# Page loads of the block compression issued by GpSimd instead of SyncE, in a two-layer hybrid decoder step

**Profile.** The page is one execution under the profiler, slowest core; times in us unless marked ns, Lnnn a source line. Parts: engine busy times, 40 slices in busy tenths (PEclk is TensorE's granted clock), DMA queues, the critical chain, the costliest instruction groups (busy, mean ns, idle before and its releaser), DMA issues. The chain is left out here.

```text
span 1649.5 us, 23120 instructions
## 1 busy us (share of the span) xinstructions
PE 1415.7 (86%) x9048; PEld 1159.5 (70%) x9048; DVE 801.4 (49%) x1294; ACT 612.0 (37%) x1152; POOL 137.2 (8%) x122
## 2 busy tenths in 40 slices
PE   4799899799999869996168998989999997799952
PEld 4698666799997756664156976659999976566631
DVE  2134666533333766653722236655333357656438
ACT  2152367422221235653123424773222112456431
POOL 0003000000000112211100020000000001221111
PEclk9899999899999979999579999999999997899985
DMA  7423300322223648973444243012222255599724
GB/s 239 128 72 135 114 15 2 119 87 83 75 76 131 272 160 326 349 283 119 166 145 126 72 147 105 3 53 83 87 87 75 67 209 193 183 335 354 289 85 153
DMA packets 71295, 239.15 MB, mean 145 GB/s; under 512 B 27946, under 2 KB 36024, under 8 KB 61516
## 3 DMA queue, kind: packets, MB, share of 16 engines
q1 hardware_dynamic: 61388, 218.43, 38.1%
q0 software_dynamic: 9792, 19.17, 3.3%
HBM read 224.02 MB, written 34.22 MB: 157 GB/s over the span
## 5 line engine op out<-in xcount | busy, mean ns | idle before, releaser
L1317 PE MATMUL ps<-xT_high,w_high 128*128 128x288 f32 x768 | 229.4, 299 | 16.9 <-DVE w_ring_low L1443 16.9
L1318 PE MATMUL ps<-xT_low,w_high 128*128 128x288 f32 x768 | 227.7, 296 | 0.0
L1319 PE MATMUL ps<-xT_high,w_ring_low 128*128 128x288 f32 x768 | 226.7, 295 | 0.0
L472 PE MATMUL ps<-z_w_high_part,oT_low 128*128 128x454 f32 (+1 forms) x320 | 122.1, 382 | 52.3 <-DVE z_w_ring_low L932 35.9
L1317 PEld LDWEIGHTS ps<-xT_high,w_high 128*128 128x128 f32 x768 | 145.8, 190 | 19.0 <-DVE w_ring_low L1443 18.7
L1318 PEld LDWEIGHTS ps<-xT_low,w_high 128*128 128x128 f32 x768 | 146.4, 191 | 0.0
L1319 PEld LDWEIGHTS ps<-xT_high,w_ring_low 128*128 128x128 f32 x768 | 146.3, 190 | 0.0
L1416 ACT ACTIVATE tanh_gate<-ps 128x576 f32<-128x576 f32 x48 | 31.3, 652 | 303.1 <-PE ps L1319 303.1
L932 DVE TENSOR_TENSOR z_w_ring_low<-z_w_ring,z_w_high_part 128x908 fp32r<-128x908 f32 (+1 forms) x40 | 44.1, 1103 | 164.8 <-ACT z_w_high_part L779 164.8
L1690 PE MATMUL ps<-down,hidT 128*128 128x512 f32 x256 | 117.2, 601 | 5.2 <-ACT hidT L1741 2.7
L474 PE MATMUL ps<-z_w_high_part,xT_low 128*128 128x454 f32 (+1 forms) x320 | 120.6, 377 | 0.0
(11 more groups left out here) (314 smaller groups left out, 3118.8 us busy)
## 6 DMA issues: line engine op xcount, KB each, us to landing
gate_up<-in_we SPq DMA_DIRECT2D x32, 2048.0 KB, 10.5
down<-in_we SPq DMA_DIRECT2D x32, 1024.0 KB, 8.7
w_ring<-in_wm SPq DMA_DIRECT2D x32, 640.0 KB, 4.0
z_w_ring<-in_wtm SPq DMA_DIRECT2D x32, 454.0 KB, 3.6
w_ring<-in_wm SPq DMA_DIRECT2D x16, 768.0 KB, 4.4
y_rows<-expert_rows SPq DMA_DIRECT2D x8, 1024.0 KB, 8.4
w<-in_w SPq DMA_DIRECT2D x2, 2048.0 KB, 8.0
sel_pages<-in_sel_pages SPq DMA_DIRECT2D x32, 128.0 KB, 2.0
```

The source lines that it names most:

```text
L472: pe.matmul(out, w[0], x[0], start=first, stop=False)
L1317: pe.matmul(out, w[0], x[0], start=first, stop=False)
L1318: pe.matmul(out, w[0], x[1], start=False, stop=False)
L1319: return pe.matmul(out, w[1], x[0], start=False, stop=last)
```

**Old kernel.**

| what | value |
|---|---|
| median of 3 runs | 1655.02 us (1650.58 to 1655.41) |
| profiled execution, its time / its span | 1651.15 / 1649.5 us |
| busy: PE, DVE, ACT, POOL | 1415.7 (86%), 801.4 (49%), 612.0 (37%), 137.2 us (8%) |
| 40 to 60 us: PE busy, granted clock, DMA share | 12.34 us, 0.91, 0.54 |
| 60 to 80 us: the same | 18.85 us, 0.84, 0.37 |
| 860 to 880 us: the same | 12.45 us, 0.89, 0.57 |
| longest wait of PE in 28 to 90 us | 8.8 us, on ACT's copy out of PSUM |
| longest wait of PE in 855 to 925 us | 7.5 us, on ACT's copy out of PSUM |
| starts of VectorE's residual of units 3 and 4 (first layer) | 31.04 and 37.24 us, 6.2 us apart |
| page load, 128 KB, x32: issue to landing, median | 4.1 us (first tile), 2.6 us (second) |

**Task.**

```python
def gather_pages(pool, page_table):
    g = pool[page_table]                     # (8, 2) pages of 128 rows
    return g.reshape(g.shape[0], g.shape[1] * g.shape[2], *pool.shape[1:][1:])

def compress_blocks(x, pe, w1, b1, w2):
    n, l, h, d = x.shape
    nc = (l - CMP_LEN) // CMP_STRIDE + 1
    idx = np.arange(nc)[:, None] * CMP_STRIDE + np.arange(CMP_LEN)[None, :]
    blk = x[:, idx] + pe[None, None, :, None, :]
    blk = jnp.swapaxes(blk, 2, 3).reshape(n, nc, h, CMP_LEN * d)
    hid = jax.nn.gelu(blk @ w1 + b1)
    return hid @ w2

def token_mixers(h, pos0, past, lw):
    z = h @ lw['w_in']
    ...
    cmp_all = jnp.concatenate([past['cmp'].astype(new_cmp.dtype), new_cmp], 1)
    ...
```

**Patch.** The 16 page loads and the reads of their numbers move from SyncE, behind the load of unit 4, to GpSimd, which waits for the end of unit 0 as SyncE had (the first page tile lies in the memory of `qT`). The small load `pe_rows` stays on SyncE and gets a semaphore of its own, which ScalarE waits for at its use.

```diff
+    pe_in = sem("cmp_pe_in")
...
                     sp.dma_start(k.const[:, :], io["consts"]).then_inc(const_in, 16)
-                    for j in range(NPAGES):
-                        page = sp.value_load(k.pt[0:1, j:j + 1], min_val=0, max_val=N_POOL - 1)
-                        at = j % 8 * PAGE // 2
-                        sp.dma_start(pages[j // 8][:, :, :, at:at + PAGE // 2], io["cmp_pages"][l, page]
-                                     ).then_inc(pages_in, 16)
                 if u == RING + 2:
-                    sp.dma_start(pe_rows[:, :, :], io["peT"][l]).then_inc(pages_in, 16)
+                    sp.dma_start(pe_rows[:, :, :], io["peT"][l]).then_inc(pe_in, 16)
...
                 k.pool.after(pool.memset(k.kcT[(1 - h) * HD:(2 - h) * HD, h, :], 0.0))
+            unit_ended(pool, 0)
+            for j in range(NPAGES):
+                page = pool.value_load(k.pt[0:1, j:j + 1], min_val=0, max_val=N_POOL - 1)
+                at = j % 8 * PAGE // 2
+                pool.dma_start(pages[j // 8][:, :, :, at:at + PAGE // 2], io["cmp_pages"][l, page]).then_inc(pages_in, 16)
             pool.wait_ge(const_in, 16)
...
                 if part == 0:
-                    act.wait_ge(pages_in, 16 * (NPAGES + 1))
+                    act.wait_ge(pages_in, 16 * NPAGES)
...
                 else:
+                    act.wait_ge(pe_in, 16)
                     for h in range(NKV):
```

**Effect.** New time over old: 0.9855, so faster.

| | before | after |
|---|---|---|
| median | 1655.22 us (1650.58 to 1656.83) | 1629.36 us (1626.13 to 1634.03) |
| ratio of the times, 95% interval | | 0.9855 (0.9829 to 0.9882) |
| profiled execution, time / span | 1651.15 / 1649.5 us | 1631.70 / 1630.2 us |
| busy: PE, DVE, ACT, POOL | 1415.7, 801.4, 612.0, 137.2 us | 1415.6, 801.4, 612.8, 157.8 us |

The medians differ by 25.9 us. The ratio is estimated from all executions that were compared and is not the quotient of the two medians; it puts the gain at 24.0 us, with an interval of 19.5 to 28.3 us (1655 times 1 minus the ratio and its bounds). Of the thirteen executions behind the 1657.23 us given for the kernel before in three of the experiments, one was slow (1673.62 us), and the ratios leave it out.

A forecast was written before the change was run, and what follows sets the result against it. The prediction took TensorE to bound the kernel where the change acts, the projection. Removing the excess of both layers, 11.3 + 9.3 = 20.6 us, gave 1655.0 - 20.6 = 1634.4 us; it predicted 1635 us, range 1630 to 1646.

The forecast's parts named there:

- The step from SyncE to TensorE: Projection, each layer: page loads delay unit 5's weights to 55.42 us, ScalarE waits 22.49 us, TensorE stops in unit 4.
- the excess of three units over 18.6 us: VectorE's residuals, unit 4 to 7: 29.9 and 27.9 us instead of 18.6; the whole excess, 20.6 us, should go.
- One reading behind it: Projection on TensorE: twenty units of matmuls, 6.2 us each at the full granted clock.
- What GpSimd would need: Page loads on GpSimd: 1 to 4 us a page, most likely 2 to 2.5; 3.5 us available, so in time.
- The slower kernel that the forecast feared: GpSimd needs 5 us a page, pages 23 us late in each layer, time 1680 us; chance of slower 0.06.

**Why the prediction was right.**

**The cause of the gain.** The changed kernel is faster because SyncE no longer issues 16 page loads between the weight loads of units 4 and 5 of the projection. That held the load of unit 5 back to 55.42 us. ScalarE, which works in program order, waited 22.49 us for those weights with its copies of the first chunk's results out of PSUM queued behind them, and TensorE stopped 8.8 us in the first layer and 7.5 us in the second for want of a bank. With the wait came a lowered clock: 0.79 and 0.82 of 2.4 GHz over the 16 and 15 us around the gaps, 1.00 there after the change. When TensorE went on, its matmuls started 0.38 us apart instead of 0.21, until 5.4 us after the wait in the first layer and 3.4 us after it in the second, some 4 us lost in all by an estimate from these distances; with the 16.3 us of wait that is the whole of what the projections lost. The projections of both layers took 231.8 us before and 211.5 us after. With all pages left on SyncE, but only four behind each of four weight loads, they took 211.7 us; with the pages on GpSimd and the load of unit 5 made to wait for them, 229.5 us. So what decides is when the load of unit 5 goes out, which the place in SyncE's order sets, and neither the engine that issues the pages nor the queue that carries them.

**The step from SyncE to TensorE** was that the pages block one weight load, this blocks ScalarE, and this costs a PSUM bank. It holds in every kernel tried. When ScalarE got unit 5 in the first layer, and what TensorE then waited:

| kernel | ScalarE rounds unit 5 at, us | TensorE's wait, us | projection of layer 1, us |
|---|---|---|---|
| all on SyncE, four behind each of four weight loads | 43.41 | none | 106.6 |
| the change | 43.58 | none | 105.8 |
| the change, in a second comparison | 43.19 | none | 106.3 |
| eight pages on SyncE, eight on GpSimd | 49.96 | none | 105.7 |
| all on SyncE, page numbers fixed | 52.70 | 1.6 | 108.0 |
| on GpSimd, load of unit 5 held for them | 57.42 | 6.1 | 114.7 |
| before | 59.71 | 8.8 | 117.3 |

Above about 51 us each microsecond of delay is about a microsecond of wait, and below it there is none. In the last two rows the projection grows by more than the wait: by 8.9 and 11.5 us over 105.8, which is 2.8 and 2.7 us beyond it. There the granted clock from 47 to 63 us was 0.83 and 0.79, and TensorE's matmuls behind the gap ran slower for some 5.5 us. With page numbers fixed, after a wait of 1.6 us, the clock stayed at 1.00, and the 0.6 us beyond the wait are within the scatter of the rows without a wait (105.7 to 106.6 us).

**The size of the gain.** The forecast took the excess of three units over 18.6 us, 11.3 + 9.3 = 20.6 us, from the distances between VectorE's residuals, and said that all of it would go. Those distances became 18.65 and 18.64 us, and the projections got shorter by 20.3 us: the term was right. One reading behind it was loose: not all of the twenty units take 6.2 us, as four of them are narrower and took 3.2 us each in the changed kernel (98.26 to 110.98 us for the four). They lie behind the gap, and the sum does not use them.

The time forecast, 1635 us, was 5.6 us above the 1629.4 measured, which lies 0.6 us under the low end of the stated range, 1630 to 1646 us. No trace shows a further mechanism behind this distance. In a second comparison the changed kernel took 1630.9 us beside 1650.9 us, and the kernel before had medians of 1655.2, 1657.2 and 1650.9 us in three comparisons. The rest of the profiled executions, without the projections, was between 1413 and 1434 us long in seven of them, in no order of what had been changed. It went with the granted clock: the stretch between the two projections took 702 us before and 703 us after the change, both at 0.93, and 715 us at 0.91 with the page numbers fixed. By the ratios, though, the four comparisons without a gap put the gain at 21.5 to 24 us, each with 20 us inside its interval. So 20 us are explained, and whether a few more are real is open.

**What GpSimd would need** was the term that was mis-sized, with no effect on the sum. The forecast had 1 to 4 us a page, most likely 2 to 2.5, from 0.99 us for a gather of 128 rows and the four times as many runs of a page. GpSimd was busy 0.75 us on a page and began one every 1.22 us, the read of the page's number within. Four times the runs did not cost more than the gather, so the page lies near the lower end of the forecast; why was not looked into. The pages were all issued by 51.5 us, 23 us before ScalarE's first sort of them at 74.95 us. The slower kernel that the forecast feared, with 5 us a page, was far away: there was time for 3.5 us a page.

**What the gain is not.** The Trainium skill, page "DMA: Bandwidth & Descriptors", section "Issuing engines are not separate DMA queues", has it that starting transfers from several engines saves only the sequencer's time to start them, usually little beside the transfers. The trace agrees that the transfers themselves gained nothing: a page took 6.1 and 5.0 us to land in place of 4.1 and 2.6. It differs on "usually little": SyncE was held for 23 us by 2 MB of pages, and this stood in front of a load with a deadline. The Trainium skill's page "Perfetto Trace Analysis", section "DMA Optimizations", says that balancing the transfers over the engines that can issue them may help where making their descriptors is the bottleneck. With all pages still on SyncE, four behind each of four weight loads, the projections took 211.7 us against 211.5, so here another order on one engine did as much.

**What stays open.** Of SyncE's 23 us, 6 are the reads of the page numbers, as the kernel with fixed numbers shows (17.3 us for the 16 loads). Why the first eight of its loads took 1.4 us each and the others 0.76 was not tried; the DMA engines were busy for 0.97 of the time during the first eight and 0.69 during the others. With the pages on GpSimd and the load of unit 5 held back until they had landed, the kernel was at 0.9953 (0.9923 to 0.9982) of before: the interval leaves 3 to 13 us of gain, of which its projections account for 2.3 us.

**What to carry to other kernels.**

Look in the queue that feeds a ring of weights for a batch of small loads between two of its members: price it by the time from its first issue to the next weight load, not by its bytes, and compare that with the ring's slack. What decides is a deadline, so here half the batch elsewhere, or the same batch in pieces shorter than one unit of work, gained as much as moving all of it. Where an engine works in program order, a late input also delays what stands behind it, and the wait shows at a third engine under another name.

**What was not expected of the hardware.**

- 128 KB in 512 runs of 256 bytes took GpSimd 0.75 us to issue, less than a gather of 128 rows of 4 KB (0.99 us); it took SyncE 0.55 us by the instruction, but its loads began 1.6 us apart (first eight) and 1.4 us apart (second eight) with the reads of the page numbers; without them the second eight took 0.76 us each.
- A page was 528 packets on the hardware queue and 48 on the software queue.
- While constants and pages were moving and the DMA engines were busy all the time (share 1.00 from 37.0 to 43.5 us), the 454 KB of unit 5 reached ScalarE 7.0 us after their issue (36.57 to 43.58 us) in the changed kernel, where 3.6 us is the median to landing of such loads from 28 to 90 us.
- After a wait of 8.8 us TensorE started its first 14 matmuls 0.38 us apart, at a granted clock of 0.50; after a wait of 1.6 us, in the kernel with fixed page numbers, the clock stayed at 1.00.
